# Gated recurrence: gates begin on six units; output gate's units and half of the output projection stand between its level products; final norm by head

**Profile.** The page is one execution under the profiler, slowest core; times in us unless marked ns, Lnnn a source line. Parts: engine busy times, 40 slices in busy tenths (PEclk is TensorE's granted clock), DMA queues, the critical chain, the costliest instruction groups (busy, mean ns, idle before and its releaser), DMA issues.

```text
span 2736.1 us, 34391 instructions
## 1 busy us (share of the span) xinstructions
PE 2353.6 (86%) x15129; PEld 1643.3 (60%) x15148; DVE 774.8 (28%) x1458; ACT 337.2 (12%) x597; POOL 8.7 (0%) x13
## 2 busy tenths in 40 slices
PE   7999889999999999999999998897666766666665
PEld 5888768888888789888886876752211211111221
DVE  5454544484000555511023218540000000000000
ACT  1101231101001232111012210110000000000000
POOL 0000000000000100000000000000000000000000
PEclk9999999999999999999999999988778887788777
DMA  8889235886445240044442212359999999999997
GB/s 346 360 340 382 101 139 197 358 341 256 152 148 189 93 143 15 35 163 144 139 154 79 91 62 96 157 234 427 428 426 428 427 427 427 428 427 427 428 427 331
DMA packets 70098, 709.52 MB, mean 259 GB/s; under 512 B 7776, under 2 KB 7904, under 8 KB 8672
## 3 DMA queue, kind: packets, MB, share of 16 engines
q1 hardware_dynamic: 69984, 707.79, 64.1%
HBM read 706.71 MB, written 1.05 MB: 259 GB/s over the span
## 4 chain that ended last, share of the span: by engine, by line
PE 62%; DMA 29%; DVE 7%; ACT 1%; issue 1%; SPq 0%; DVEq 0%
DMA arena<-in_experts 13%; PE ps L652 11%; PE ps L659 11%; PE ps L666 11%; DMA ring<-in_experts 10%; PE ps L695 5%; PE ps L1009 5%; DMA hT_sq<-in_experts 5%; PE ps L813 4%; PE ps L1200 2%; PE ps L1230 2%; PE ps L625 1%; PE ps L1007 1%; DMA arena<-in_ada 1%; PE ps L711 1%; PE ps L725 1%
## 5 line engine op out<-in xcount | busy, mean ns | idle before, releaser
L1200 PE MATMUL ps<-arena 128*32 128x512 f32 x1376 | 220.9, 778 | 138.5 <-DMA arena<-in_experts 138.5
L652 PE MATMUL ps<-hT_sq,arena 128*128 128x256 f32 x1408 | 321.0, 381 | 4.8 <-ACT hT_sq L1307 4.8
L659 PE MATMUL ps<-hT_sq,arena 128*128 128x256 f32 x1408 | 318.3, 379 | 0.0
L666 PE MATMUL ps<-hid,arena 128*128 128x256 f32 x1408 | 311.1, 379 | 0.0
L652 PEld LDWEIGHTS ps<-hT_sq,arena 128*128 128x128 f32 x1408 | 267.7, 191 | 47.6 <-issue 11.0
L659 PEld LDWEIGHTS ps<-hT_sq,arena 128*128 128x128 f32 x1408 | 267.5, 190 | 36.4
L666 PEld LDWEIGHTS ps<-hid,arena 128*128 128x128 f32 x1408 | 267.5, 190 | 36.4
L1200 PEld LDWEIGHTS ps<-arena 128*32 128x32 f32 x1376 | 43.1, 127 | 314.5 <-DMA arena<-in_experts 224.2
L1648 DVE CUSTOM_DVE_ANT_0 hT_sq<-arena 128x1024 f32<-128x1024 f32 x184 | 213.4, 1220 | 11.2 <-DMA arena<-in_ada 10.8
L1279 ACT ACTIVATE arena<-ps 128x512 f32<-128x512 f32 (+5 forms) x145 | 86.9, 609 | 1002.0 <-PE ps L1209 314.0
L1675 DVE TENSOR_TENSOR hid<-sil,ps 128x256 f32<-128x256 f32 x88 | 37.0, 421 | 568.6 <-ACT sil L1317 568.4
(11 more groups left out here) (354 smaller groups left out, 2154.0 us busy)
## 6 DMA issues: line engine op xcount, KB each, us to landing
arena<-in_experts SPq DMA_DIRECT2D x129, 2048.0 KB, 41.0
arena<-in_ada SPq DMA_DIRECT2D x96, 1024.0 KB, 10.4
ring<-in_experts SPq DMA_DIRECT2D x42, 2048.0 KB, 41.1
ring<-in_ring_w SPq DMA_DIRECT2D x52, 1024.0 KB, 5.0
arena<-in_ffn_gate SPq DMA_DIRECT2D x44, 1024.0 KB, 5.8
arena<-in_ffn_up SPq DMA_DIRECT2D x44, 1024.0 KB, 6.0
arena<-in_ffn_down SPq DMA_DIRECT2D x44, 1024.0 KB, 4.9
hT_sq<-in_experts SPq DMA_DIRECT2D x21, 2048.0 KB, 41.2
```

What stands on the lines that cost most here:

```text
L652: last = mm(ps[:, ft, 0:T], gate3[:, kt, ft * P:(ft + 1) * P], h3[:, kt, :], start=kt == 0, stop=kt == KT - 1)
L659: last = mm(ps[:, ft, T:2 * T], up3[:, kt, ft * P:(ft + 1) * P], h3[:, kt, :], start=kt == 0, stop=kt == KT - 1)
L666: last = mm(acc(m), down3[:, ft, m * P:(m + 1) * P], hid3[:, ft, :], start=False, stop=True, skip_group_check=True)
L1200: last = mm(ps[32 * n:32 * n + 32, part, :], e_xe[:, kt, :], w[:, (kt % 2) * SLOT + n * 512:(kt % 2) * SLOT + (n + 1) * 512], start=kt == ...
```

**Timings so far.**

| what | value |
|---|---|
| median of 3 runs | 2738.01 us (2736.69 to 2740.78) |
| the profiled execution, its own time / its span | 2738.21 us / 2736.1 us |
| PE, PEld, DVE, ACT busy, share of the span | 86%, 60%, 28%, 12% |
| all DMA, share of 16 engines, whole span | 259 GB/s, 64.1% |
| stretch 1490 to 1650 us (projection, hyena): PE / DVE busy, granted clock | 158.79 / 36.56 us, 1.00 |
| stretch 1736 to 1778 us (output sums, norm, projection): PE / DVE busy, granted clock | 40.82 / 13.84 us, 1.00 |
| stretch 1778 to 1814 us (norm, routing): PE / DVE busy, granted clock, DMA share | 31.92 / 26.50 us, 0.73, 0.33 |
| stretch 1861 to 2700 us (experts): PE busy, DMA share and rate | 559.72 us, 1.01, 427 GB/s |
| VectorE's reciprocal of 128x256 / of 128x1024 | 1.75 us / 6.55 us |
| the product of the output sums, in the chain | 1736.34 to 1745.42 us |

**Computes.**

```python
h  = modulate(rmsnorm(x, norm1_g), sh1, sc1)       # 256 tokens
hc = modulate(rmsnorm(ctx, norm1_g), sh1c, sc1c)   # 256 context tokens
p, pc = h @ w_in, hc @ w_in                        # 3*512 hyena columns, then q, i, zf, zb, g of 512 each
y_hy = hyena_mixer(p[..., :1536], ...)

# gated recurrence, 4 heads of 128, both directions d
q = silu(q) * 128 ** -0.5
f_d = lb_d + (1 - lb_d) * sigmoid(z_d);  k_d = 1 - f_d
S_t = diag(f_t) S_{t-1} + k_t v_t^T;     o_t = S_t^T q_t      # v = i; S_0 is the final state over the context
o = o_forward + o_backward
y_hg = rmsnorm(o, hg_norm_g) (by head) * silu(g)

mix = concat([rmsnorm(y_hy, hy_norm_g), y_hg]) @ w_out
x = x + g1 * mix
x = x + g2 * ec_moe(modulate(rmsnorm(x, norm2_g), sh2, sc2))   # 16 experts, each takes 32 tokens
```

**Modification.** The columns of `w_in` are reordered so that the units run hyena, zf, zb, q, i, g. VectorE begins the gates after unit 16 of 22 (before the four of i and the two of g) and after its hyena part. The two units of g and tiles 0 to 3 of the output projection are cut into sixteen pieces, `beside(i)`, of four matmuls each (8 records); TensorE executes one after each direction's product of a level, in place of the dummy matmuls `keep_clock`. The level products are handed over by direction instead of by level, and VectorE takes a direction's product before it scales for the next. The last norm is done by head, so that a tile of the projection starts when its head is ready. The hyena half of the mix moves to a buffer of its own. The third expert transfer now waits for the second half of the output sums, which come in two halves.

```diff
+    w = w[[0, 1, 2, 3, 4, 5, 10, 11, 12, 13, 6, 7, 8, 9, 14, 15]]
...
         mix3 = h3
+        mix_hy = sq3[:, 4:8, :]
...
         for s in range(16):
-            what = "hy" if s < 6 else ("q", "i", "zf", "zb", "g")[(s - 6) // 2]
+            what = "hy" if s < 6 else ("zf", "zb", "q", "i", "g")[(s - 6) // 2]
             B2_UNITS.append((s, what, False))
             if what in ("i", "zf", "zb"):
                 B2_UNITS.append((s, what, True))
+        B2_FIRST = len(B2_UNITS) - 2
+        B2_GATED = max(u for u, unit in enumerate(B2_UNITS) if unit[1] in ("zf", "zb", "q")) + 1
         B2_LAST = [max(u for u, unit in enumerate(B2_UNITS) if unit[0] == s) for s in range(16)]
...
-            sp.wait_ge(sem("hg_out"), 1)
+            sp.wait_ge(sem("hg_out"), 2)
...
-                        pe.wait_ge(sem(ready), kt + 1)
+                        pe.wait_ge(sem(ready), kt - kts[0] + 1)
...
-                for u, (s, what, context) in enumerate(B2_UNITS):
+                for u, (s, what, context) in enumerate(B2_UNITS[:B2_FIRST]):
...
+            def beside(i):
+
+                if i < 8:
+                    u = B2_FIRST + i // 4
+                    s, j, part = B2_UNITS[u][0], i % 4 // 2, i % 2
+                    if i % 4 == 0:
+                        landed(SEQ_B2 + s)
+                        pe.wait_ge(sem("b2_evac"), u - 1)
+                    w = tiles(slot(SEQ_B2 + s), 256)
+                    for kt in range(4 * part, 4 * part + 4):
+                        last = mm(ps[:, u % 2, j * T:(j + 1) * T], w[:, kt, j * P:(j + 1) * P], h3[:, kt, :],
+                                  start=kt == 0, stop=kt == KT - 1)
+                    if i % 4 == 3:
+                        last.then_inc(sem("b2_unit"), 1)
+                else:
+                    kt, m0 = (i - 8) // 2, 4 * (i % 2)
+                    if i == 8:
+                        pe.wait_ge(sem("b2_evac"), len(B2_UNITS))
+                    if i % 4 == 0:
+                        landed(48 + kt // 2)
+                    for m in range(m0, m0 + 4):
+                        last = mm(half(0, m), slot(48 + kt // 2)[:, (kt % 2) * D + m * P:(kt % 2) * D + (m + 1) * P],
+                                  mix_hy[:, kt, :], start=kt == 0 and m % 2 == 0, stop=False, skip_group_check=True)
+                    if i % 4 == 3:
+                        last.then_inc(sem("proj_slot"), 1)
+
             def hgrn():
 
-                keep_clock(7, 46)
                 pe.wait_ge(sem("hg_gates"), 1)
-                pe.wait_ge(sem("b2_evac"), len(B2_UNITS))
...
                 for d in range(2):
                     for tt in range(TT):
                         for h in range(HGH):
-                            last = tr(ps[:, 2 * d + tt, h * P:(h + 1) * P], x_k[:, d, h, tt * P:(tt + 1) * P], ident)
+                            last = tr(ps[:, 4 + 2 * d + tt, h * P:(h + 1) * P], x_k[:, d, h, tt * P:(tt + 1) * P], ident)
                         last.then_inc(sem("hg_ctx_t"), 1)
+                beside(0)
                 pe.wait_ge(sem("hg_ctx_kt"), 4)
                 for d in range(2):
                     for h in range(HGH):
                         for tt in range(TT):
-                            last = mm(ps[:, 4 + d, h * P:(h + 1) * P], x_kt[:, d, tt, h * P:(h + 1) * P],
+                            last = mm(ps[:, 2 + d, h * P:(h + 1) * P], x_kt[:, d, tt, h * P:(h + 1) * P],
                                       x_v[:, tt, h * P:(h + 1) * P], start=tt == 0, stop=tt == 1)
                     last.then_inc(sem("hg_state"), 1)
-
+                def level(d, kk, qq):
+                    for tt in range(TT):
+                        for h in range(HGH):
+                            last = mm(ps[:, 4 + 2 * d + tt, h * P:(h + 1) * P],
+                                      kk(d)[:, h, tt * P:(tt + 1) * P], qq(d)[:, h, tt * P:(tt + 1) * P],
+                                      start=True, stop=True)
                     last.then_inc(sem("hg_level"), 1)
 
-
                 pe.wait_ge(sem("hg_gates"), 2)
-                level(0, lambda d: g_k[:, d], lambda d: g_q)
+                for d in range(2):
+                    level(d, lambda d: g_k[:, d], lambda d: g_q)
                 pe.wait_ge(sem("hg_state_s"), 2)
                 for lev in range(NLEV):
-                    if lev >= 1:
-                        pe.wait_ge(sem("hg_taken"), lev)
-                        keep_clock(4 * ((lev + 1) % 2), 8)
-                    pe.wait_ge(sem("hg_scaled"), lev + 1)
-                    level(lev + 1, lambda d: g_K[:, d], lambda d: g_Q[:, d])
-
-                pe.wait_ge(sem("hg_scaled"), NLEV + 1)
-                pe.wait_ge(sem("hg_taken"), NLEV)
+                    for d in range(2):
+
+                        pe.wait_ge(sem("hg_taken"), 2 * lev + d + 1)
+                        pe.wait_ge(sem("hg_scaled"), 2 * lev + d + 1)
+                        level(d, lambda d: g_K[:, d], lambda d: g_Q[:, d])
+                        beside(2 + 2 * lev + d)
+
                 for d in range(2):
+                    pe.wait_ge(sem("hg_scaled"), 2 * NLEV + d + 1)
                     for h in range(HGH):
-                        last = mm(ps[:, d, h * P:(h + 1) * P], g_K[:, d, h, d * P:(d + 1) * P],
+                        last = mm(ps[:, 4 + d, h * P:(h + 1) * P], g_K[:, d, h, d * P:(d + 1) * P],
                                   g_Q[:, d, h, (1 - d) * P:(2 - d) * P], start=True, stop=True)
                 last.then_inc(sem("hg_cross"), 1)
-                keep_clock(2, 18)
                 pe.wait_ge(sem("hg_cross_s"), 1)
-                pe.wait_ge(sem("hg_taken"), NLEV + 1)
-                pe.wait_ge(sem("hg_scaled"), NLEV + 2)
+                pe.wait_ge(sem("hg_taken"), 2 * NLEV + 2)
+                pe.wait_ge(sem("hg_scaled"), 2 * NLEV + 3)
                 for h in range(HGH):
-                    o, e0 = half(2, h), slice(h * P, (h + 1) * P)
-                    mm(o, g_S[0][:, h, :], g_Q[:, 0, h, :], start=True, stop=False, skip_group_check=True)
+                    o, e0 = half(6, h), slice(h * P, (h + 1) * P)
+                    mm(o, g_S[0][:, h, :], g_Q[:, 0, h, :], start=h % 2 == 0, stop=False, skip_group_check=True)
                     mm(o, g_S[1][:, h, :], g_Q[:, 1, h, :], start=False, stop=False, skip_group_check=True)
                     for d in range(2):
                         for tt in range(TT):
...
                                start=False, stop=False, skip_group_check=True)
                         last = mm(o[:, (1 - d) * P:(2 - d) * P], g_v[:, d, e0], g_X[:, d, h, :],
                                   start=False, stop=d == 1, skip_group_check=True)
-                last.then_inc(sem("hg_out"), 1)
-                keep_clock(6, 6)
-                pe.wait_ge(sem("hg_os"), 2)
+                    if h % 2:
+                        last.then_inc(sem("hg_out"), 1)
                 for b in range(2):
-                    last = mm(ps[:, 4 + b, :], ones, sq[:, b * 512:(b + 1) * 512], start=True, stop=True)
-                last.then_inc(sem("hg_out"), 1)
-
-                k_outer(lambda m: half(0, m), 48, mix3, "proj_slot", kts=range(0, 4))
+                    pe.wait_ge(sem("hg_os"), 2 * b + 2)
+                    mm(ps[:, 4 + b, :], ones, sq[:, b * 512:(b + 1) * 512], start=True, stop=True).then_inc(sem("hg_out"), 1)
+                keep_clock(6, 8)
 
             def hyena_turn():
                 pe.wait_ge(sem("hy_conv"), 1)
@@ -1123,8 +1149,7 @@
 
             def b2_out():
 
-                pe.wait_ge(sem("hg_mixed"), 1)
-                k_outer(lambda m: half(0, m), 48, mix3, "proj_slot", kts=range(4, KT))
+                k_outer(lambda m: half(0, m), 48, mix3, "proj_slot", kts=range(4, KT), ready="hg_mixed")
...
                     act.wait_ge(sem("hg_ctx_t"), i + 1)
-                    copy(x_kt[:, i // 2, i % 2, :], ps[:, i, :]).then_inc(sem("hg_ctx_kt"), 1)
+                    copy(x_kt[:, i // 2, i % 2, :], ps[:, 4 + i, :]).then_inc(sem("hg_ctx_kt"), 1)
                 act.wait_ge(sem("hg_state"), 2)
...
+                for j in range(2):
+                    u = B2_FIRST + j
+                    act.wait_ge(sem("b2_unit"), u + 1)
+                    f(g_g[:, 2 * j:2 * j + 2, :], ps[:, u % 2, :].rearrange("p (h t) -> p h t", t=T), ACT.Silu) \
+                        .then_inc(sem("b2_evac"), 1)
                 act.wait_ge(sem("hg_cross"), 1)
-                copy(g_X, ps[:, 0:2, :].rearrange("p d (h s) -> p d h s", s=P)).then_inc(sem("hg_cross_s"), 1)
-                act.wait_ge(sem("hg_out"), 1)
-                copy(g_F[:, 0], two(ps[:, 2:4, :])).then_inc(sem("hg_os"), 1)
-                act.wait_ge(sem("hg_os"), 1)
-                f(sq3[:, 0:4, :], g_F[:, 0], ACT.Square).then_inc(sem("hg_os"), 1)
-                root(g_F[:, 1])
+                copy(g_X, ps[:, 4:6, :].rearrange("p d (h s) -> p d h s", s=P)).then_inc(sem("hg_cross_s"), 1)
+                for b in range(2):
```

(92 more changed lines are left out.)

**Outcome.** New time over old: 0.9889, so faster.

The changed kernel took 2707.19 us (median of 4 runs, 2705.32 to 2709.34) against 2738.01 us: a ratio of 0.9889, 95% interval 0.9875 to 0.9903, or 31 us faster. A fourth execution of the kernel before took 2792.22 us, in a slower state of the chip, and is left out of its median. The profiled execution has a span of 2703.5 us, against 2736.1 us.

The account below looks back on a forecast made before the run. VectorE was taken to bound the levels, TensorE the stretches around them, and transfers the experts. Gains of 20.3 and 12 us less 1 us for hand-overs gave 31 us, hence 2707 us, 8 in 10 between 2700 and 2718.

Parts of the forecast that it names:

- The early start: Ahead of the levels: VectorE begins the gates after hyena and takes its first level near 1650.7 instead of 1671.0, 20.3 us won.
- The levels: From the first level to 1734.0: VectorE stays the limit narrowly, 3.9 us a direction against TensorE's 3.6; 1 us added for hand-overs.
- The step that missed: In the recurrence's level products: the granted clock of 0.97 should not fall with more matmuls; no loss counted for the output sums.
- The tail: Behind the output sums: half the projection, 13.8 us, is gone and the norm by head shows instead, 12 us won.
- The gain reached the end: From routing to the end: transfers at 427 GB/s set the end, and transfer 9 is issued earlier by the whole gain.

**Why the prediction was right, with one step that missed.**

The cause of the measured gain is that TensorE's work between the projection of the inputs and the routing was taken off the path and put into the idle time of a recurrence that VectorE bounds. By the profiles the levels begin 21.1 us earlier, and the output projection ends 11.8 us sooner behind the output sums; of that, 4.6 us are lost again in between.

- **The early start, forecast as 20.3 us, was 21.1.** Two things make it, and each was priced. With the two g units moved between the level products, but the old order of the units, the levels began 23.5 us behind the 20th unit instead of 34.4: 10.9 us. With the gates also begun at the end of hyena, 13.3 us: another 10.2. Reading who waits last was the step that mattered: VectorE's idle time of 30.5 us ahead of the gates went to zero, but TensorE's i units, transposes, state products and two pieces then set the start, so a third of those 30 us came back as waits behind the gates (3.99 us for the transposes, 5.48 us for the first product). The two pieces ahead of the first product stand on the chain with 1.73 us each; no run shows what leaving them out there would give.
- **The levels, forecast 1 us longer, were 1.6 us longer.** VectorE stayed the bound, as forecast: a direction took 4.00 us instead of 3.93, while TensorE needed 2.0 us of product and 1.9 us of piece. That is near to full: only 0.25 us of each 4.00 was idle. TensorE waited for VectorE ahead of each of the 14 products there, and VectorE waited for none. With the projection's pieces replaced by dummies of the same length a direction still took 4.00 us, so a real piece costs no more than a dummy; a place left empty was not tried. 0.7 us of the 1.6 is VectorE's wait for the cross product behind the last level, which belongs to the next point.
- **The step that missed is TensorE's clock behind the levels.** The prediction's sum had no term for the output sums, which took 9.1 us before, and its argument that the granted clock should not fall with more matmuls looked at the levels alone. In the levels it did not fall (1.00). Behind the last one no pieces are left, and the change had also taken away the dummies of that place: TensorE stood idle for 2.83 us ahead of the second cross product and for 2.61 us ahead of the output sums, the granted clock was 0.51 from 1711 to 1721 us, the lower of its two levels (1.2 of 2.4 GHz), and the sums took 11.9 us. With dummy matmuls in these two gaps the clock stayed at 1.00, the sums took 8.8 us, and they ended 3.4 us sooner. In three more variants with these gaps empty the sums took 10.9 to 11.2 us, and in the two of them that keep the order of the units they ended 1.8 and 2.0 us later than with the dummies. The kernel before had filled the same place with 18 dummies, and its clock, down to 0.81 from 1727 to 1736 us, was back at 1.00 for the sums. The Trainium skill, page "TensorE: Matmul & The Clock Gate", section "What's actually happening", says that the throttled state is the default and that activity releases it, and lists half and full rate as the two states; the trace agrees, with 0.51 behind the idle gaps and 1.00 once they were filled.
- **The tail, forecast as 12 us won, gave 11.8.** This gain belongs to two edits together, and to neither alone. From the end of the output sums to the end of the projection the kernel before took 31.8 us. With the norm by head alone (the projection's half left behind the sums) it took 30.1 us, where the 1.7 us come from the start of the projection, 2.4 us behind the sums instead of 4.2, and with the half moved alone (the norm still done whole) 28.1, but with both 20.0. Before, the half hid the norm's latency, so taking it away alone mostly uncovers the norm, and shortening a hidden norm wins little. The edits won 1.7 and 3.7 us apart and 11.8 together.
- **The gain reached the end, as forecast.** From expert 0 to the end, where transfers at 427 GB/s set the pace, the two profiles take 922.5 and 921.4 us: the stream of weights simply starts earlier.

That the forecast sum of 31 us met the medians so closely is partly chance. In the two profiles the changed stretch is worth 28.3 us, about 3.4 us less than it would be at full clock; another 2.1 us came from ahead of it and 2.2 from behind it, where the two kernels do the same work. That code varies by as much from one execution to the next: the sums of the context's norm, which stand ahead of everything changed, began at 1490.4 us in the changed kernel's profile, at 1492.5 in that of the kernel before and at 1492.9 to 1494.1 in the profiles of the four variants, so the 2.1 us from ahead cannot be put down to the change. One profile of each kernel gives the terms of the changed stretch, but the total only to about 3 us.

**What to carry to other kernels.**

Where one engine bounds a long chain of small steps, the other engine's idle time in it is room for work from before and behind the chain; size the pieces so that product plus piece stay under the bounding engine's step (here 3.9 of 4.0 us), and look for what then sets the start of the chain. Two edits can be worth little apart and much together when each hides the other's gain, so price work that hides a latency together with the latency. When dummy matmuls are replaced by real ones, look at the places behind the last piece too: here the granted clock fell to 0.51 there.

**What the runs showed of the hardware.**

- In the changed kernel, TensorE's second cross product ran at half speed after an idle gap of only 2.83 us (1.99 us, against 1.16 us for the first one, ahead of the gap). After a second gap of 2.61 us the output sums began at that speed too, at 1714.96 us, and came to full speed at about 1720.4 us, having run without a gap in between. It does not always fall that early: in three variants with the same first gap (2.82 to 2.83 us) the second cross product took 1.16, 1.16 and 1.32 us, and the sums behind the second gap began slowly all the same (1.19 us for the first pair).
- VectorE's reciprocal in f32 took 1.75 us for 128x256 and 6.55 us for 128x1024, against 1.22 us for a product of 128x1024. Cut into four it costs 7.0 us in total, and only the first 1.75 us stand on the path.
- The same routing product, 24 records, took 7.56, 8.29, 9.36 and 10.27 us in four executions, at granted clocks of 0.71, 0.64, 0.57 and 0.52: a stretch in which the granted clock is not 1.00 is not a constant of the program.
